# Two-layer mixer and mixture-of-experts kernel: expert weights moved in halves, tokens of two pairs gathered in fp32r

## What was changed

Each load of expert weights is cut in two: the first and the second half of the rows that a partition holds, 1 MB per expert, on a semaphore for each half of the stage. Gate, up and down wait for each half of both experts and release it when their matmuls on it are issued through. The gathers of pairs 0, 2, 4 and 6 take the tokens of two pairs at once, 256 columns, with `u2` split into a high and a low fp32r part; the part after each up stage of an odd pair stands in two pieces around the scatter. In the even pairs and the last one the scatter stands ahead of the transposes of the hidden rows, in other PSUM banks. The gates are multiplied into the place matrix `Pg` ahead of its transpose and come back as a sum over its row on ACT, in place of two matmuls. `xT` moves into the place of the modulation rows, so the experts wait for the stores of these rows; the gate row's scale is folded into the modulation row in DVE, and GpSimd's multiplication is gone. The final gain is loaded once the pooling residual of layer 1 has been added.

```diff
-        modrow = sb("modrow", [P, 6, F])
         prow = sb("prow", [40, P])
...
+        with nc.sbuf_tensor("sb_modrow", [P, 6, F], F32) as modrow:
+            pass
+        with nc.sbuf_tensor("sb_u2_high", [P, D], F32R) as u2_high:
+            pass
+        with nc.sbuf_tensor("sb_gathered_below", [P, D], F32), nc.sbuf_tensor("sb_gathered", [P, KC, T], F32) as xT:
+            pass
+        sb("modrow_place", [P, 6, F])
...
-        xT = area(0, [KC, P], M)
+        u2T = area(16, [KC, T], M)
         sg = area(4, [F], M)
...
-        yg_lo = area(0, [D], low_part)
-        yg_hi = area(0, [D], scatter_parts)
-        PT = [area(4 + n, [NT * P], scatter_parts) for n in range(2)]
+        u2_lo = area(8, [NT, D], moe_split)
+        u2_hi = [area(0, [D], moe_split), u2_high[:]]
+        yg_lo = area(20, [D], moe_split)
+        yg_hi = area(24, [D], moe_split)
+        PT = [area(28 + n, [NT * P], moe_split) for n in range(2)]
+        P2 = area(34, [NT, T], moe_split)
         rs = area(30, [3 * KB], M)
...
-            return 16 * sum(1 for x in range(m % MRING, m + 1, MRING) if x != M_POOL)
+            return 32 * sum(1 for x in range(m % MRING, m + 1, MRING) if x != M_POOL)
...
-        def m_used(m):
+        def m_used(m, part=1):
             if m == M_POOL:
                 return pool_y, 4
             l, pair, stage, _ = m_what(m)
-            return MAIN[stage + "_done"], l * PAIRS + pair + 1
+            return MAIN[stage + "_done"], 2 * (l * PAIRS + pair) + part + 1
...
-            def load_moe(m):
-                l, pair, stage, half_ = m_what(m)
+            def load_moe(m, part):
+
                 if m < MRING - RING:
                     sp.wait_ge(y_done, 2 * NT)
                 elif m < MRING:
-                    sp.wait_ge(*used_a(N_MOE0 - MRING + m))
+                    sp.wait_ge(*used_a(N_MOE0 - MRING + m + 1))
                 else:
-                    sp.wait_ge(*m_used(m - MRING))
-                src = moe_src(l, stage, 2 * pair + half_)
-                sp.dma_start(as_rows(m_slot(m), src.shape[1]), src).then_inc(m_loaded[m % MRING], 16)
+                    sp.wait_ge(*m_used(m + 1 - MRING, part))
+                for e in range(2):
+                    l, pair, stage, half_ = m_what(m + e)
+                    src = moe_src(l, stage, 2 * pair + half_)
+                    k = src.shape[1]
+                    rows = slice(part * k // 2, (part + 1) * k // 2)
+                    sp.dma_start(as_rows(m_slot(m + e), k)[:, rows, :], src[:, rows, :]).then_inc(
+                        m_loaded[(m + part) % MRING], 16)
...
-            for m in range(M_LAYER):
-                load_moe(m)
+            for m in range(0, M_LAYER, 2):
+                for part in range(2):
+                    load_moe(m, part)
...
+            def gather_two(g, part):
+
+                s = MAIN
+                pe.wait_ge(s["p_ready"], 3 * g + 1)
+                if part:
+                    pe.wait_ge(s["xT_act"], 2 * g + 1)
+                    pe.wait_ge(s["xT_dve"], 2 * g + 1)
+                for kk in range(4):
+                    cols = slice((4 * part + kk) * P, (4 * part + kk + 1) * P)
+                    o = psum[4 + kk // 2][:, kk % 2 * T:(kk % 2 + 1) * T]
+                    for tt in range(NT):
+                        mm(o, u2_hi[tt][:, cols], P2[:, tt, :], start=tt == 0, stop=False)
+                        last = mm(o, u2_lo[:, tt, cols], P2[:, tt, :], start=False, stop=tt == NT - 1)
+                    if kk % 2:
+                        last.then_inc(s["xg_ps"], 1)
+
+            def landed_part(n, stage, part):
+                m = m_item(n, stage, part)
+                return m_loaded[m % MRING], m_landed(m)
+
+            def up_or_gate(sems, n, stage, w, side=0):
                 bank = psum[STAGES.index(stage)]
                 for k in range(KC):
                     if stage == "g" and k % 4 == 0:
-                        pe.wait_ge(sems[("xT_act", "xT_dve")[k // 4]], n + 1)
+                        for ready in ("xT_act", "xT_dve"):
+                            pe.wait_ge(sems[ready], n // 2 * 2 + k // 4 + 1 if sems is MAIN else n + 1)
+                    if sems is MAIN and k % 4 == 0:
+                        pe.wait_ge(*landed_part(n, stage, k // 4))
                     for e in range(2):
-                        last = mm(bank[64 * e:64 * e + 64, :], xT[:, k, 64 * e:64 * e + 64], w[e][:, k * F:(k + 1) * F],
+                        at = P * side + 64 * e
+                        last = mm(bank[64 * e:64 * e + 64, :], xT[:, k, at:at + 64], w[e][:, k * F:(k + 1) * F],
                                   start=k == 0, stop=k == KC - 1, tile_position=(0, 64 * e), skip_group_check=True)
-                last.then_inc(sems[stage + "_done"], 1)
+                    if k % 4 == 3:
...
             def places_T(sems, n):
 
+                if sems is MAIN:
+                    pe.wait_ge(sems["p_ready"], n // 2 * 3 + n % 2 + 2)
+                else:
+                    pe.wait_ge(sems["p_ready"], n * 2 + 2)
                 for tt in range(NT):
-                    tr(psum[7][:, tt * P:(tt + 1) * P], Pm[:, tt, :], ident)
-                for tt in range(NT):
-                    last = mm(psum[7][:, NT * P:NT * P + 2], Pm[:, tt, :], pair_gates[:, tt, :], start=tt == 0,
-                              stop=tt == NT - 1)
+                    last = tr(psum[7][:, tt * P:(tt + 1) * P], Pg[:, tt, :], ident)
                 last.then_inc(sems["PT_ps"], 1)
...
                 pe.wait_ge(sems["hT"], n + 1)
                 for q in range(4):
+                    if sems is MAIN and q % 2 == 0:
+                        pe.wait_ge(*landed_part(n, "d", q // 2))
                     for nh in range(2):
                         for e in range(2):
                             last = mm(psum[2 + nh][64 * e:64 * e + 64, :], hT[:, q, 64 * e:64 * e + 64],
                                       w[e][:, q * D + nh * F:q * D + (nh + 1) * F], start=q == 0, stop=q == 3,
                                       tile_position=(0, 64 * e), skip_group_check=True)
-                last.then_inc(sems["d_done"], 1)
-
-            def scatter(sems, n, buf, taken_T):
+                    if q % 2:
+                        last.then_inc(sems["d_done"], 1)
...
-                gather(s, first)
+                gather_two(first // 2, 0)
+                gather_two(first // 2, 1)
                 for n in range(first, end):
-                    w = landed_pair(n, "g")
+                    gathers = n % 2 and n + 1 < end
+                    w = slots_of(n, "g")
                     if n > first + 1:
                         pe.wait_ge(s["sc_add"], 4 * (n - 1))
-                    up_or_gate(s, n, "g", w)
+                    up_or_gate(s, n, "g", w, n % 2)
                     places_T(s, n)
-                    up_or_gate(s, n, "u", landed_pair(n, "u"))
+                    up_or_gate(s, n, "u", slots_of(n, "u"), n % 2)
                     if n == first:
                         pe.wait_ge(L["routed"], l + 1)
                         go = pe.value_load(flag[0:1, l:l + 1])
-                    if n + 1 < end:
-                        gather(s, n + 1)
-                    hidden_T(s, n)
-                    if n > first:
+                    if gathers:
+                        gather_two((n + 1) // 2, 0)
+                        hidden_T(s, n)
                         pe.wait_ge(s["PT"], n + 1)
                         scatter(s, n - 1, (n - 1) % 2, n + 1)
-                    down(s, n, landed_pair(n, "d"))
+                        gather_two((n + 1) // 2, 1)
+                    else:
+                        if n > first:
+                            pe.wait_ge(s["silu"], n + 1)
+                            pe.wait_ge(s["PT"], n + 1)
+                            scatter(s, n - 1, (n - 1) % 2, n + 1, SCAT_BANKS_EVEN)
+                        hidden_T(s, n)
+                    down(s, n, slots_of(n, "d"))
...
+                act.wait_ge(s["u2"], NT * l + 1)
+                A(u2_hi[0], u2[:, 0], ACT.Copy).then_inc(s["u2T_act"], 1)
...
-                A(PT[buf], psum[7][:, 0:NT * P], ACT.Copy)
-                for e in range(2):
-                    last = A(slot_gate[buf][64 * e:64 * e + 64, :], psum[7][64 * e:64 * e + 64, NT * P + e:NT * P + e + 1],
-                             ACT.Copy)
-                last.then_inc(sems["PT"], 1)
+                A(PTg, psum[7][:, 0:NT * P], ACT.Copy, accum_out=slot_gate[buf])
+                A(PT[buf], psum[7][:, 0:NT * P], ACT.Sign).then_inc(sems["PT"], 1)
...
                 act.wait_ge(s_col, 96 + 32 * l)
+                act.wait_ge(s_stored, 16 * EARLY_STORES)
                 route(l)
-                act.wait_ge(pool_chain, GATE_SCALED)
+                act.wait_ge(s_col, 128)
+                act.wait_ge(s_stored, 16 * len(ROWS))
                 go = experts(l)
...
+                for tt in range(NT):
```

(126 more changed lines are left out.)

33 lines of the change are left out of this document (17 added, 16 removed).

## The computation

```python
for layer in range(DEPTH):
    ...                                       # mixer, h_l = h_l + g1 * y_l
    h_l = h_l + g2 * grouped_moe(modulate(rms_norm(h_l, norm2_g[layer]), sh2, sc2),
                                 w_router, b_router, w_gate[layer], w_up[layer], w_down[layer])
return rms_norm(h_l, final_g)

def grouped_moe(u, w_router, b_router, w_gate, w_up, w_down):
    ...                                       # gates: two experts of one group for each token
    for e in range(N_EXPERTS):
        h = jax.nn.silu(u @ w_gate[e]) * (u @ w_up[e])
        y = y + gates[..., e:e + 1] * (h @ w_down[e])
    return y
```

## Where the time went without the edit

| what | before |
|---|---|
| time, median of 3 runs | 884.24 us (882.96 to 884.56) |
| time of the profiled execution | 885.57 us |
| span of the profiled execution | 883.8 us |
| PE busy (matmul) | 805.3 us, 91% of the span |
| DVE, ACT, POOL busy | 331.2, 198.4, 69.9 us |
| moved by DMA | 286.48 MB, 324 GB/s over the span |
| share of PE in the chain that ended last | 78% |
| share of DMA in that chain | 8% |

### Profiler output for the unedited kernel

How to read it: one execution, slowest core, us unless ns; L and a number is a source line. 1 busy time by engine, 2 the same in 40 slices (tenths; PEclk the granted TensorE clock), 3 DMA queues, 4 the chain that set the end, 5 groups by cost and what they waited for, 6 DMA issues and landing times.

```text
span 883.8 us, 10105 instructions
## 1 busy us (share of the span) xinstructions
PE 805.3 (91%) x4231; PEld 443.3 (50%) x4231; DVE 331.2 (37%) x643; ACT 198.4 (22%) x380; POOL 69.9 (8%) x101
## 2 busy tenths in 40 slices
PE   2699999999998899599999999977899999999992
PEld 0376677557556684345354443535454454444431
DVE  2353337478405755112233222324612323133223
ACT  3124225223104633011111111101311111111111
POOL 3100000000353611100000000001000000000000
PEclk9899999999998999699999999998999999999996
DMA  9967756707849659999999999999339999999951
GB/s 353 414 233 300 290 209 263 286 3 284 299 58 289 30 196 384 423 403 423 428 429 428 426 427 426 428 415 425 118 156 420 432 427 427 427 427 427 427 234 73
DMA packets 36337, 286.48 MB, mean 324 GB/s; under 512 B 3586, under 2 KB 4666, under 8 KB 17856
## 3 DMA queue, kind: packets, MB, share of 16 engines
q1 hardware_dynamic: 32896, 277.88, 76.3%
q0 software_dynamic: 3168, 7.33, 5.2%
q10 hardware_dynamic: 224, 0.57, 0.2%
HBM read 284.68 MB, written 1.07 MB: 323 GB/s over the span
## 4 chain that ended last, share of the span: by engine, by line
PE 78%; DMA 8%; DVE 7%; ACT 2%; issue 2%; POOL 1%; DVEq 0%; ACTq 0%; SPq 0%
PE bank L862 25%; PE bank L886 13%; PE bank L851 7%; PE bank L562 4%; PE bank L648 3%; PE bank L645 3%; PE bank L620 3%; PE bank L622 3%; PE bank L621 3%; DMA sb_mixer_arena<-in_rpb 3%; DMA sb_ring<-in_w_mod 2%; PE bank L899 2%; PE bank L900 2%; DMA sb_moe_arena<-mod_rows_scratch 1%; DVE sb_mixer_arena L1379 1%
## 5 line engine op out<-in xcount | busy, mean ns | idle before, releaser
L862 PE MATMUL bank<-sb_ring_b,sb_moe_arena 128*64 128x512 f32 x512 | 143.5, 603 | 8.1 <-ACT sb_moe_arena L1169 8.1
L862 PE MATMUL bank<-sb_ring,sb_moe_arena 128*64 128x512 f32 x512 | 141.2, 594 | 0.0
L862 PEld LDWEIGHTS bank<-sb_ring_b,sb_moe_arena 128*64 128x64 f32 x512 | 44.9, 139 | 77.2 <-issue 77.0
L862 PEld LDWEIGHTS bank<-sb_ring,sb_moe_arena 128*64 128x64 f32 x512 | 44.7, 137 | 67.7 <-issue 67.6
L886 PE MATMUL bank<-sb_ring,sb_moe_arena 128*64 128x512 f32 x256 | 70.8, 595 | 1.6 <-ACT sb_moe_arena L1208 1.6
L886 PE MATMUL bank<-sb_ring_b,sb_moe_arena 128*64 128x512 f32 x256 | 70.8, 595 | 0.0
L851 PEld LDWEIGHTS bank<-sb_moe_arena 128*128 128x128 f32 x512 | 61.6, 201 | 14.4 <-issue 11.4
L851 PE MATMUL bank<-sb_moe_arena 128*128 128x128 f32 x512 | 64.7, 287 | 2.8 <-DVE sb_moe_arena L1640 2.8
L1169 ACT ACTIVATE sb_moe_arena<-bank,sb_mod2T 128x128 f32<-128x128 f32 (+1 forms) x72 | 28.0, 469 | 151.1 <-PE bank L851 127.3
L562 PE MATMUL bank<-sb_ring,sb_small 128*32 128x512 f32 x384 | 49.0, 636 | 14.1 <-DMA sb_ring<-in_w_mod 14.1
L1651 DVE TENSOR_TENSOR sb_moe_arena<-sb_moe_arena,bank 128x512 f32<-128x512 f32 x16 | 16.9, 1055 | 114.1 <-PE bank L862 114.1
(11 more groups left out here) (231 smaller groups left out, 992.3 us busy)
## 6 DMA issues: line engine op xcount, KB each, us to landing
sb_ring<-in_w_mod SPq DMA_DIRECT2D x24, 2048.0 KB, 12.3
sb_ring_b<-in_w_gate SPq DMA_DIRECT2D x16, 2048.0 KB, 15.9
sb_ring_b<-in_w_up SPq DMA_DIRECT2D x16, 2048.0 KB, 17.5
sb_ring<-in_w_down SPq DMA_DIRECT2D x16, 2048.0 KB, 22.7
sb_ring<-in_w_gate SPq DMA_DIRECT2D x16, 2048.0 KB, 17.1
sb_ring_b<-in_w_down SPq DMA_DIRECT2D x16, 2048.0 KB, 20.0
sb_ring<-in_w_up SPq DMA_DIRECT2D x16, 2048.0 KB, 19.6
sb_ring<-in_w_in SPq DMA_DIRECT2D x8, 2048.0 KB, 17.3
```

What stands on the lines that cost most here:

```text
L862: last = mm(bank[64 * e:64 * e + 64, :], xT[:, k, 64 * e:64 * e + 64], w[e][:, k * F:(k + 1) * F], start=k == 0, stop=k == KC - 1, tile_po ...
```

## Measured

Faster: a run takes 1.3% less time than it did.

| | before | after |
|---|---|---|
| time, median of 4 runs | 884.40 us (882.96 to 884.73) | 873.04 us (870.03 to 874.09) |
| ratio | | 0.9869, 95% interval 0.9845 to 0.9893 |
| time and span of the profiled execution | 885.57, 883.8 us | 872.05, 870.2 us |
| first gate matmul to end of last down matmul, layer 0 | 370.60 to 590.92: 220.3 us | 365.07 to 585.18: 220.1 us |
| the same, layer 1 | 646.09 to 864.20: 218.1 us | 641.33 to 851.75: 210.4 us |

A forecast was written before the change was run, and what follows sets the result against it. The prediction took TensorE as setting the pace before and DMA as becoming the bound at the end of each layer. It summed 884.2 - 10.4 (layer 0) - 11 (layer 1) - 2 (final gain) = 861 us, range 854 to 871.

The forecast's parts named there:

- TensorE sets the pace before, with the stream close behind: Experts before the change: a pair takes 27.67 us on TensorE; DMA, full at 428 GB/s, needs 29.4 us per pair.
- About 12 us less TensorE work per layer: Experts: four gathers saved, 15 us, places about 2.4 us less, exposed transposes about 1 us in five pairs.
- The stream moves its bytes at the rate of before: Expert weight stream: rate kept despite half-size transfers; layer 0's 100.7 MB take 236 us, layer 1's stream ends near 848.8 us.
- strongest way to a slower kernel: Weight streams: half-size transfers at 400 GB/s make them 16 and 12 us longer, time 889 us; chance of slower 0.05.
- Half a down stage and a landing delay behind the last byte: End of layer 1: half a down stage (3.5 us) plus a landing delay follow the stream, ending at 853 against 864.2 us.
- The earlier start in layer 0 is lost to DMA later: Layer 0: experts start earlier without GpSimd's multiplication, but most of that start is lost to DMA; the layer gains 10.4 us.
- The final gain off the end, 2 us: End of kernel: loading the final gain early takes 4.0 us of DMA off; the norm's chain needs about 2, leaving 2 us.

## Review

### Why the prediction missed

The prediction was 861 us with a range of 854 to 871; 873.04 us was measured. The forecast of which way held, and so did its main reason: TensorE's work per pair gets shorter, and the weight stream then sets the end of each layer. What failed is the size, and above all the rate of the stream. The whole sum was 23.4 us, and 13.6 us were seen from profile to profile, 9.8 less. By the medians it was 11.4 us; the other 2.2 us are the spread of executions, as the profile before was 1.2 us above its median and the one after 1.0 us below.

The main cause of the measured outcome: the weight stream and not TensorE sets the end of both layers. The 12.58 MB of a pair take 29.9 us at the 421 GB/s measured, against 26.04 us of TensorE's work, and the full ring at the start of a layer covers only part of this. With a sixth of the weight bytes left out (down loads halved, TensorE's work unchanged) the kernel took 852.4 us, 20.6 us less than with all bytes, and each layer's experts 206.5 us instead of 220.1 and 210.4; some 3 us of the 20.6 lie ahead of the experts, in the spread of the mixer.

Step by step:

- **TensorE sets the pace before, with the stream close behind.** Right. In the kernel before a pair took 27.67 us, with DMA full at 427 GB/s and the stream of layer 1 through only 5.5 us ahead of the start of the last down stage.
- **About 12 us less TensorE work per layer.** Right within the layer. The gather for two pairs took 1.92 us for each of its two pieces, 3.84 us (3.77 assumed); the transposes directly ahead of the down stage cost 0.7 us in the even pairs. Freed of DMA by the smaller down loads, layer 1 took 206.5 us against 218.1, 11.6 us less, and layer 0 206.5 against 220.3, 13.8 us less, of which 2.2 are its first gate stage, at 1.2 GHz for part of its 9.25 us before. What the sum left out is the work ahead of the layer: splitting `u2` (2.27 us on DVE) and the first gather for two pairs (7.0 us up to the first gate matmul, 5.5 before) stand in the chain, and the way from layer 0's last down stage to layer 1's first gate matmul grew from 55.2 to 56.2 us.
- **The stream moves its bytes at the rate of before.** This is the step that failed, with the largest part of the miss. The packets are half as large (1464 packets for 21.33 MB in 50 us before, 2881 for 21.00 MB after), and the rate went from 427 to 421 GB/s. Both kernels with whole loads read 426 to 427, both with halves 421, with the old gather as with the new. The bytes of layer 0 (100.7 MB) take 239.1 us and not 235.7, those behind the full ring of layer 1 (83.9 MB) 199.3 and not 196.5: by this working 6.2 us of the 9.8 missing. One interval measures it: with the changed kernel's loads put back to whole ones, the last up weights of layer 0 landed 3.1 us sooner after the first load was issued. The prediction named a lower rate as its strongest way to a slower kernel, with a loss of 6% and 28 us (by its own bytes the second stream would be 14 us longer and not 12); it came with 1.4%, and the sum had it at zero. In the kernel with smaller down loads the rate fell within one stream: 401 GB/s over 5 us of packets of 4.1 KB, 424 over the 17.5 us of 7.3 KB before, the engines full in both. So the rate goes with the size of the packets, or with that of the transfers, which shrank with them; no run held one and varied the other.
- **Half a down stage and a landing delay behind the last byte.** Too short. The last transfer that TensorE waited for was the second half of the last up weights, not of the down weights: behind it stand half an up stage, the scatter, the transposes and their way through ACT, then a whole down stage, 13.9 us. The last down half had landed at 846.1 us, ahead of the 848.2 us at which its half stage began. In layer 1 the down stage ended 5.6 us behind the stream and not 4.2, which is 1.4 us more.
- **The earlier start in layer 0 is lost to DMA later.** Right. The experts began 5.5 us earlier and ended 5.7 us earlier, with 13.6 us of TensorE's lead held by the stream. With 3.2 us of delay put back ahead of them, the end of the layer, counted from the first load, moved by 0.1 us and the time was 871.9 us. In the sum, layer 0 was to gain 10.4 us and gained 5.7. Of the 4.7 us missing 3.4 are the rate; the rest, 1.3 us, is about what the longer tail costs, which is 13.9 us from the last up weights in this layer too. The start of the stream at 340 us was a guess, as the row read for it shows DMA full only from 345 to 354 us.
- **The final gain off the end, 2 us.** Too much: it was 1.1 us, from 19.6 to 18.5 us between the last down stage and the end of the span.

By places the 9.8 us are 4.7 in layer 0, 1.0 between the layers, 3.3 in layer 1 (11 forecast, 7.7 measured) and 0.9 at the end, with rounding. By terms layer 1 does not close as well: rate and tail would make 4.2 us there, 0.9 more than is missing, and this rest was not traced. The range was too narrow for a sum whose main terms were differences between two long streams: 1.4% of 200 to 240 us of stream is 3 us per layer, a quarter of each gain.

The halves earned their place in spite of the rate. With the rest of the change kept and the loads whole, the kernel took 878.3 us, 5.3 us more: the rate was 426 GB/s, but the whole of the last up stage stood behind its last weights, and in layer 1 it ran in 8.78 us instead of 7.02, at 1.2 GHz for part of it (granted clock 0.81 over 9 us). With the halves alone put on the kernel before, the time fell by 3.5 us to 880.9 us, although TensorE's stages were the same: in its profile a 512 KB row that the experts of layer 0 waited for landed in 8.54 us and not in 12.33, and the first gate stage behind it, at 1.2 GHz for part of its 9.25 us before, took 7.09 us. So the halves are worth 3.5 us by themselves, the rest of the change 6.1 us, and both together 11.4.

### What to carry to other kernels

Where TensorE binds and DMA is full as well, work out the stage's bytes, less those that the ring holds at its start, over the rate, and set this beside TensorE's time: the stage gets no shorter than the larger of the two, and here an earlier start of the stage was worth nothing, as the stream set its end. At the end of a stage that the stream binds, count from the last transfer that something long stands behind, not from the last byte. Cutting transfers in two lowered the rate by 1.4% and shortened the last wait; here it paid because each stage could work on one half while the other was on its way. Measure the rate at the new size before you sum: a per cent of a long stream is a large part of a small gain.

### What the runs showed of the hardware

- One core drew 427 GB/s from HBM over whole stages with packets of 14.6 KB on average (21.33 MB by 1464), and 421 GB/s with 7.3 KB (21.00 MB by 2881), the engines full in both; over 5 us with packets of 4.1 KB (1.99 MB by 486) it was 401 GB/s. The Trainium skill, "DMA: Bandwidth & Descriptors", section "Bandwidth", has 425 GB/s for a transfer of 16 MB with one core running, which the trace agrees with (427), and about 358 GB/s as the share of each core where both cores of an HBM domain stream, which no run here shows.
- A load on GpSimd's queue landed sooner beside a weight stream of smaller packets: the 512 KB row took 12.33 us in the kernel before and 10.4 us in the changed kernel with whole loads, and 8.54 us in the kernel before with halves, 9.0 us in the changed kernel and 8.77 us in it with the wait put back, each time with 414 to 421 GB/s moving. The Trainium skill, "DMA: Bandwidth & Descriptors", section "Queues, rings and completion order", says that each engine takes turns between its queues by whole packets. The five landings agree with that in their direction, if the packets of the profile are those of the page; that it is the cause was argued and not isolated.
- In the second half of layer 0 the issuing queue of the changed kernel was held up by the full engines: from 467.4 to 543.5 us the chain that ended last runs through its issues alone, most of them 2.13 us long for 1.05 MB, and the up weights issued at 543.57 us landed 27.66 us later:

```profile
526.37 6.29 SPq L518
532.71 2.13 SPq L518
534.88 2.13 SPq L518
...
543.57 27.66 DMA sb_ring<-in_w_up
```

  At the start of the layer four such issues took 2.01 us together, so 2.13 us is not the cost of an issue; with the longer ones among them, four issues (4.19 MB) took 9.9 us, which is the stream's 421 GB/s. The Trainium skill, "Perfetto Trace Analysis", section "What "DMA-bound" means", reads solid slices on an issuing engine's track as the sequencer's own limit, descriptor generation. Here the slices are nearly solid, but the engines are at a share of 1.01 as well and the rate is the same as where the queue has pauses, so the issues only mirror the full engines.
